# Moving eight adaLN modulation weight groups into the convolution stage, and rearranging the final RMS norm of an encoder layer

### What is the reference?

```python
def _trunk_layer(x, c, ...):
    mod = jax.nn.silu(c) @ w_ada + b_ada
    sh1, sc1, gt1, sh2, sc2, gt2 = [m[:, None, :] for m in jnp.split(mod, 6, axis=-1)]
    h = _rmsnorm(x, norm1_g) * (1 + sc1) + sh1
    proj = h @ w_in                       # q, k, v, glu_in, gates g_a, g_b
    ...                                   # sliding-window attention -> y_a
    y_b, new_conv = _conv_module(glu_in, prev, dw_w, dw_b, conv_ln_g, conv_ln_b, w_conv_out)
    x = x + gt1 * ((g_a * y_a + g_b * y_b) @ w_out)
    h2 = _rmsnorm(x, norm2_g) * (1 + sc2) + sh2
    gate, up = jnp.split(h2 @ w_ffn_up, 2, axis=-1)
    x = x + gt2 * ((jax.nn.silu(gate) * up) @ w_ffn_down)
    return x, new_k, new_v, new_conv      # then y = rmsnorm(x, final_g)
```

### Which lines change?

The eight groups of `w_ada` move up in the list of loads and are computed inside the convolution loop of super-tile 0, one group after each channel block, in banks 6 and 7 of PSUM. The sums and the sums of squares for the convolution's layer norm are issued in two loops in place of one. The final norm writes its unused squares into `hT` in place of a region of `poolt`; its nine tiles still follow all of FFN down in program order. FFN down counts its PSUM banks by itself.

```diff
-        def mod_scalars(q, which):
+        def mod_scalars(q, which, gis=(0, 1), bank_fn=None):
             gvec = 0 if q < 3 else 1
-            for gi in range(2):
+            for gi in gis:
...
-                    b = next_bank()
+                    b = (bank_fn or next_bank)()
...
-        def mod_rows(which):
-            for gi in range(2):
+        def mod_rows(which, gis=(0, 1), bank_fn=None):
+            for gi in gis:
...
+            if s_ == 0:
+                for c0 in (2048, 2560, 3072, 3584, 4096, 4608, 5120, 5632):
+                    wplan_add(plain_group(w_ada, c0))
             wplan_add(plain_group(w_in, 4608)); wplan_add(plain_group(w_in, 5120))
             wplan_add(plain_group(w_co, 0)); wplan_add(plain_group(w_co, 512))
-            if s_ == 0:
-                wplan_add(plain_group(w_ada, 2048)); wplan_add(plain_group(w_ada, 2560))
-            if s_ == 0:
-                for q in (3, 4):
-                    wplan_add(plain_group(w_ada, q * 1024))
-                    wplan_add(plain_group(w_ada, q * 1024 + 512))
             wplan_add(plain_group(w_o, 0)); wplan_add(plain_group(w_o, 512))
...
-            if s_ == 0:
-                wplan_add(plain_group(w_ada, 5120)); wplan_add(plain_group(w_ada, 5632))
...
                 if c + 1 < 8:
                     build_diag(c + 1, 0)
                     build_diag(c + 1, 1)
+                if s_ == 0:
+                    mb = [0]
+
+                    def bank67():
+                        mb[0] += 1
+                        return 6 + (mb[0] % 2)
+                    item = [(mod_rows, 0, 0), (mod_rows, 0, 1), (mod_scalars, 3, 0), (mod_scalars, 3, 1),
+                            (mod_scalars, 4, 0), (mod_scalars, 4, 1), (mod_rows, 1, 0), (mod_rows, 1, 1)][c]
+                    if item[0] is mod_rows:
+                        mod_rows(item[1], gis=(item[2],), bank_fn=bank67)
+                    else:
+                        mod_scalars(item[1], {3: 3, 4: 2}[item[1]], gis=(item[2],), bank_fn=bank67)
                 for bi, (o0, o1, z0, u0) in enumerate(cblocks):
...
+            for c in range(8):
+                for bi, (n0, n1) in enumerate(nb_c):
+                    w_ = n1 - n0
                     qi_ = yi[0] % 4
                     yi[0] += 1
...
-            if s_ == 0:
-                mod_rows(0)
-
-            if s_ == 0:
-                mod_scalars(3, 3)
-                mod_scalars(4, 2)
...
-            if s_ == 0:
-                mod_rows(1)
...
+            junkr = Res(tag + "junk").inherit(*h2res)
+
+            def final_norm(t):
...
+                act.op(lambda: nc.scalar.activation(out=hT[:, 0, 0:1024], in_=X1[:, t, :], func=AF.Square, accum_out=ss),
+                       reads=[x1res[t]], writes=[junkr, rstat])
+                act.op(lambda: nc.scalar.activation(out=sd, in_=ss, func=AF.Sqrt, scale=1.0 / D, bias=epsT[:, 0:1]),
+                       reads=[res("epsT")], writes=[rstat])
+                dve.op(lambda: nc.vector.reciprocal(out=rs_, in_=sd), writes=[rstat])
+                yi_ = t % 2
+                dve.op(lambda: nc.vector.scalar_tensor_tensor(out=ystage[yi_][:, :], in0=X1[:, t, :], scalar=rs_, in1=fgrow[:, :],
+                                                              op0=ALU.mult, op1=ALU.mult),
+                       reads=[x1res[t], rstat, res("fgrow")], writes=[ysr[yi_]])
...
+                out_evs.append(sp.dma([(dst, ystage[yi_][:, :])], reads=[ysr[yi_]]))
+            s12b = [0]
...
-                        b = next_bank()
+                        s12b[0] = (s12b[0] + 1) % 8
+                        b = s12b[0]
...
+            if True:
+                for t in range(8):
+                    final_norm(t)
+            final_norm(8)
...
-            sqb3 = cv_.v(36864, [D], BF16)
-            sq3r = mk(tag + "sq3")
...
-                act.op(lambda t=t, ss=ss: nc.scalar.activation(out=sqb3, in_=X1[:, t, :], func=AF.Square, accum_out=ss),
-                       reads=[x1res[t]], writes=[sq3r, rstat])
...
-            prev_h2res = h2res
+            prev_h2res = h2res + [junkr]
```

More of the change, by code:

```diff
@@ L1232, in build_program @@
             tgi = [0]
+            if s_ == 0:
+                ysr = [Res("ystage0").inherit(res("bgtrep")), Res("ystage1").inherit(res("bgtrep"))]
+            junkr = Res(tag + "junk").inherit(*h2res)
+            def final_norm(t):
+                k = nctr[0] % 16
+                nctr[0] += 1
+                ss = stat[:, 0, k:k + 1]
+                sd = stat[:, 1, k:k + 1]
+                rs_ = stat[:, 2, k:k + 1]
+                rstat = res(f"stat{k}")
+                act.op(lambda: nc.scalar.activation(out=hT[:, 0, 0:1024], in_=X1[:, t, :], func=AF.Square, accum_out=ss),
[7 more added lines that the diff above has]
+                       reads=[x1res[t], rstat, res("fgrow")], writes=[ysr[yi_]])
+                if t < 8:
+                    dst = yp[1024 * s_ + 128 * t:1024 * s_ + 128 * t + 128, :]
+                else:
+                    dst = ys[128 * s_:128 * s_ + 128, :]
+                out_evs.append(sp.dma([(dst, ystage[yi_][:, :])], reads=[ysr[yi_]]))
+            s12b = [0]
             for ch in range(2):
@@ L1250, in build_program @@
                                 reads=[tmpgr[i_], x1res[t]], wadd=[x1res[t]])
+                        if ch == 1 and kh == 1 and t >= 1 and False:
+                            final_norm(t - 1)
                     wdone()
+            if True:
+                for t in range(8):
+                    final_norm(t)
+            final_norm(8)
             STAGE_MARKS.append((f"{s_}:S13", pe.cnt, act.cnt, dve.cnt, pool.cnt))
-            if s_ == 0:
-                ysr = [Res("ystage0").inherit(res("bgtrep")), Res("ystage1").inherit(res("bgtrep"))]
-            sqb3 = cv_.v(36864, [D], BF16)
-            sq3r = mk(tag + "sq3")
[L1258 to L1264, removed]
-                act.op(lambda t=t, ss=ss: nc.scalar.activation(out=sqb3, in_=X1[:, t, :], func=AF.Square, accum_out=ss),
-                       reads=[x1res[t]], writes=[sq3r, rstat])
[L1267 to L1278, removed]
-            prev_h2res = h2res
+            prev_h2res = h2res + [junkr]
         for ev in out_evs:
```

### Where does the old version spend its time?

How to read it: one execution, slowest core, us unless ns; L and a number is a source line. 1 busy time by engine, 2 the same in 40 slices (tenths; PEclk the granted TensorE clock), 3 DMA queues, 4 the chain that set the end, 5 groups by cost and what they waited for, 6 DMA issues and landing times.

```text
span 2422.9 us, 33026 instructions; the slowest of 8 cores (2403.9 to 2422.9 us)
## 1 busy us (share of the span) xinstructions
PE 1899.9 (78%) x11064; PEld 950.1 (39%) x11064; DVE 753.7 (31%) x1774; ACT 606.5 (25%) x1599; POOL 431.4 (18%) x439
## 2 busy tenths in 40 slices
PE   0378999898975626899872879998989856689995
PEld 0243335454532312455331523354555323245542
DVE  2413443122223413322224134431222234332223
ACT  1413444110134103211014134441111341231102
POOL 0002332100000303110340023321000003311142
PEclk9995555999997857999985955559999978889998
DMA  7630000522001291455544300005220012445542
GB/s 172 124 61 19 1 1 1 72 36 40 1 1 28 37 187 19 54 69 70 90 76 152 59 17 1 1 2 72 36 42 1 1 20 33 113 53 69 65 74 89
DMA packets 126056, 124.79 MB, mean 52 GB/s; under 512 B 3710, under 2 KB 117502, under 8 KB 125627
## 3 DMA queue, kind: packets, MB, share of 16 engines
q0 software_dynamic: 114800, 83.65, 24.8%
q1 hardware_dynamic: 11091, 39.03, 4.7%
HBM read 193.76 MB, written 11.36 MB: 85 GB/s over the span
## 4 chain that ended last, share of the span: by engine, by line
PE 70%; DMA 9%; DVE 7%; ACT 5%; issue 4%; POOL 2%; SPq 1%; DVEq 0%; POOLq 0%; ACTq 0%
PE psum_all L1210 14%; PE psum_all L349 14%; PE psum_all L1004 11%; PE psum_all L1239 7%; PE psum_all L939 6%; PE psum_all L757 3%; PE psum_all L811 3%; PE psum_all L741 3%; DMA wsl<-w_ada 2%; PE psum_all L744 2%; PE psum_all L840 2%; ACT poolt L513 1%; DMA poolt<-maskc 1%; ACT poolt L1090 1%; POOL poolt L794 1%
## 5 line engine op out<-in xcount | busy, mean ns | idle before, releaser
L1210 PE MATMUL psum_all<-hT,wsl 128*128 128x512 bf16 (+1 forms) x2112 | 345.6, 327 | 0.0
L349 PE MATMUL psum_all<-hT,wsl 128*128 128x512 bf16 (+2 forms) x1248 | 221.9, 343 | 68.3 <-ACT poolt L1075 39.0
L1004 PE MATMUL psum_all<-poolt 128*128 128x512 bf16 x1488 | 254.4, 334 | 17.6 <-DVE poolt L993 17.6
L1210 PEld LDWEIGHTS psum_all<-hT,wsl 128*128 128x128 bf16 x2112 | 177.8, 98 | 167.6 <-issue 2.7
L794 POOL TENSOR_TENSOR poolt<-poolt 128x512 bf16<-128x512 f32 (+1 forms) x160 | 159.0, 994 | 312.9 <-DVE poolt L793 263.0
L783 ACT ACTIVATE poolt<-psum_all,poolt 128x257 f32<-128x257 f32 (+1 forms) x320 | 145.5, 460 | 216.8 <-DVE poolt L773 205.7
L1004 PEld LDWEIGHTS psum_all<-poolt 128*128 128x128 bf16 x1488 | 132.3, 98 | 139.6 <-issue 23.2
L771 DVE TENSOR_REDUCE poolt<-psum_all 128x1 f32<-128x257 f32 (+1 forms) x320 | 116.8, 406 | 216.7 <-PE psum_all L757 216.7
L349 PEld LDWEIGHTS psum_all<-hT,wsl 128*128 128x128 bf16 x1248 | 110.8, 102 | 178.4 <-issue 88.9
L1239 PE MATMUL psum_all<-wsl,poolt 128*128 128x512 bf16 x792 | 172.9, 382 | 2.7 <-DMA wsl<-w_dn 2.7
L349 PE MATMUL psum_all<-poolt,wsl 128*128 128x512 bf16 (+1 forms) x768 | 129.4, 332 | 49.1 <-ACT poolt L1090 49.1
(11 more groups left out here) (140 smaller groups left out, 2170.0 us busy)
## 6 DMA issues: line engine op xcount, KB each, us to landing
wsl<-w_up POOLq DMA_DIRECT2D x44, 512.0 KB, 7.0
poolt<-xp SPq DMA_DIRECT2D x34, 512.0 KB, 7.3
wsl<-w_in POOLq DMA_DIRECT2D x14, 1024.0 KB, 9.5
wsl<-w_ada POOLq DMA_DIRECT2D x12, 1024.0 KB, 14.2
wsl<-w_dn POOLq DMA_DIRECT2D x8, 1408.0 KB, 11.2
wsl<-w_in POOLq DMA_DIRECT2D x16, 512.0 KB, 7.6
yp<-ystage SPq DMA_DIRECT2D x16, 512.0 KB, 2.7
wsl<-w_ao POOLq DMA_DIRECT2D x4, 1024.0 KB, 9.2
```

Of the source, the lines that this page charges most:

```text
L349: fns.append(lambda kc=kc, bi=bi, n0=n0, n1=n1, fc=fc, bs=bs: nc.tensor.matmul(banks[bs[bi]][:, 0:n1 - n0], lhsT=lhsT_fn(kc, fc), rhs=rhs_ ...
L1004: fns = [lambda bi=bi, o0=o0, o1=o1, z0=z0, k=k, k0=k0, h_=h_, c=c, bs=bs: nc.tensor.matmul(banks[bs[bi]][:, 0:o1 - o0], lhsT=dg31[h_][:, ...
L1210: pe.group([lambda kc=kc, bk=bk, c0=c0, n0=n0, n1=n1: nc.tensor.matmul(banks[bk][:, 0:n1 - n0], lhsT=v[:, kc, c0:c0 + 128], rhs=hT[:, kc, ...
```

### What were the times without the change?

| what | value |
|---|---|
| median of 3 runs | 2424.14 us |
| profiled execution, its own time | 2424.42 us |
| its span, slowest core (all: 2403.9 to 2422.9) | 2422.9 us |
| TensorE matmul busy | 1899.9 us (78%) |
| VectorE / ScalarE / GpSimd busy | 753.7 / 606.5 / 431.4 us |
| the chain that ended last: PE, DMA, DVE | 70%, 9%, 7% of the span |

### What was predicted before the run?

Super-tile 0 was taken as bound by weight loads where the change acts, the receiving convolution by TensorE. Sum: 2424 - 56 - 21 - 9 + 25 + 10 = 2373 us, between 2358 and 2388 us.

### What happened to the run time?

The kernel now needs 1.7% less time.

The changed kernel takes 2385.07 us (median of 10 runs) against 2427.07 us for the kernel before in the same series: a ratio of 0.9831, 95% interval 0.9817 to 0.9845, so 42 us or 1.7% less.

The account below looks back on a forecast made before the run.

Parts of the forecast that it names:

- the way to a slower kernel that the forecast named: In the convolution, loads don't keep up, all the idle time comes along, plus VectorE's stalls: about 2430 us.
- The saving ahead of FFN up: Super-tile 0, output projections' end to FFN up: 140.15 us shrinks to super-tile 1's 84 us, so 56 us go.
- The saving ahead of FFN down: Super-tile 0, before FFN down: another 19.2 us go, and about 2 us of a slow start behind it.
- a slow start behind it: At the start of FFN down in super-tile 0: about 2 us were expected to go.
- The cost in the convolution: Super-tile 0's convolution takes in the eight groups: 25 us of their work plus 10 us of waits for PSUM evictions.
- The two named terms: In the convolution: 25 us for four gate and four shift or scale groups; 10 us of waits, 2.5 us for each of four.
- The split statistics loop: Sums and sums of squares for the convolution's layer norm, issued in two loops: counted as nothing.
- The final norm: After FFN down, first scaling follows the last eviction: about 4.5 us saved in each super-tile, 9 us in all.
- the stores were taken to set the pace unchanged: In the final norm, behind the earlier first scaling, its stores set the pace as before.
- a gain of over 2%: Whole kernel faster by over 2%: chance 0.57.
- a change within 2%: Whole kernel within 2% of the time before: chance 0.41.

### Why was the prediction right, and which terms were off?

**The main cause.** The kernel went from 2427.07 to 2385.07 us. The gain is that TensorE no longer stands idle for modulation weights. The two stretches where the eight groups stood shrank by 73.0 us together, and the convolution, which took the groups in, grew by 40.4 us. In the old places a group used its 1 MB of weights for 1 to 8 us of matmuls, and TensorE then waited for the next load (20.8, 10.6, 6.0 and 5.0 us ahead of four of the first six groups, on the profiled core), since a slot is loaded again only when its group is done. In the convolution there are over 15 us of matmuls ahead of each group, and no group waits for weights; the way to a slower kernel that the forecast named, loads that don't keep up there, did not come about. Two runs show it from both sides. With all the matmuls left in the old places, but two loads in place of eight (the groups then multiply by the same columns), the stretch ahead of FFN up fell from 138.4 to 101.2 us and the kernel already took 0.9818 of the time before; the whole change took 0.9831. And in the new place, seven of the eight loads left out changed the convolution stage from 191.3 to 191.8 us, that is, not at all. With the groups moved and nothing else changed, the ratio was 0.9842, so the other parts of the change together added next to nothing.

**The saving ahead of FFN up: right.** The forecast laid the two super-tiles side by side and expected the first to become as long as the second, 56 us less. It fell from 138.4 to 84.1 us (medians of four cores), 54.3 us less, and on core 3 both super-tiles then took 83.30 us.

**The saving ahead of FFN down: right but for 2 us.** The 19 us gap closed (18.5 us to none). Only some 7 us of it was waiting for loads: with one load in place of two 11.8 us stayed, nearly all of it matmuls, which the move carries into the convolution. The 2 us that were added for a slow start behind it were read from one core; over four cores FFN down took 85.6 us before and after.

**The cost in the convolution: right in kind, 5 us too small.** The forecast had 25 us of matmuls and 10 us in which the shift and scale groups wait for VectorE, 35 us in all; it measured 40.4 us. The two named terms were good: on core 3, TensorE spent 20.7 us in the four gate groups and 13.8 us in the four shift and scale groups, 9.3 us of that waiting. The step that failed is that the cost of a wait was taken to end with the wait. Behind each of those groups the granted clock fell (0.57 to 0.67 over the next 4 us, on core 3, where it is 1.00 behind a gate group) and the next convolution step took 17.1 to 17.5 us in place of 15.78 us, together 6 us. With the evictions put ahead of the diagonal build, the waits of 2.2 us shrank to 0.3 us, the clock over the stage rose from 0.95 to 0.99 and the stage lost 13.4 us, so the lower clock goes with the wait. Behind the first of these groups the clock fell after a stretch of 3.1 us with TensorE busy for 0.94 us; the steps behind the gate groups, which leave no such stretch, were not slowed. The Trainium skill, TensorE: Matmul & The Clock Gate, section "A second HAM failure mode: psum-queue depth-cycling", describes a kernel whose TensorE idles briefly and often between groups of matmuls as it cycles through PSUM banks, and loses throughput as its clock falls and recovers between bursts. This trace agrees, with one 2.16 us wait for a bank ahead of each slow step.

**The split statistics loop, counted as nothing: it cost 3.5 us.** The change also issues the sums and the sums of squares for the convolution's layer norm in two loops. With the groups moved and the old single loop kept, the kernel took 187.8 us from the convolution's start to the gate projection, the whole change 191.3 us. ScalarE's four buffers for squares fill while TensorE takes the plain sums first; it stood still for 5.49 us in place of 1.81 us. In the sum this is hidden by luck: the last gate group runs while ScalarE finishes the last channel block and starts the squares, a gain of about 4 us that was not forecast either, that the old loop keeps and the split one gives back.

**The final norm: half of the forecast.** It was to save 4.5 us in each super-tile, because the first scaling (VectorE multiplies a tile by its norm and by the final weights, and the store of the tile follows) would come right behind the last eviction of FFN down. It does: it starts 0.94 us after the start of that eviction, in place of 5.41 us. At the end of the kernel this saved 3.9 us (26.8 to 22.9 us behind the last matmul). In super-tile 0 it saved 0.6 us by the medians (core 3 was 3.6 us faster, core 1 1.1 us faster, cores 0 and 2 were 0.5 and 0.7 us slower), though the first scaling began as much earlier. The step that failed is that the stores were taken to set the pace unchanged. The chain that ended last, on core 0 of the kernel before, has there (the short issue steps between are left out)

```profile
1247.87 1.29 DVE ystage L1271
1249.23 5.22 DMA yp<-ystage
1254.55 1.29 DVE ystage L1271
```

and that of the changed kernel, same core,

```profile
1219.01 2.20 DVE ystage L1254
1221.28 9.20 DMA yp<-ystage
1230.57 1.30 DVE ystage L1254
```

The first store took 8.0 to 9.2 us on cores 0 to 2 in place of 5.2 to 5.6, and 8.16 us on core 3 in place of 6.69. It lands while a weight group of the next super-tile is loaded (on core 0 the DMA engines' share is 0.98 during this store and 1.13 in the kernel before, against about 0.6 during the first store of super-tile 1), and the third scaling waits for its buffer. In super-tile 1, where no weights follow, the first store took 2.6 to 2.7 us in both kernels. On all four cores the store lands 9.2 to 11.5 us after the weight load is issued, whether it was issued 4.8 us behind that load (before) or 1.2 us (after). So starting earlier there is mostly given back as a longer store. That the weights cause the slow store was read from the traces and not tried by itself.

**The sum.** 2373 us was forecast and 2385 us measured, inside the range. The misses add up: 5 us in the convolution, 5 us in the final norm, 2 us in each of the stretches ahead of FFN up and inside FFN down, about 14 us on the four cores; the slowest core moved by some 5 us more than they did, and the kernel before took 2427 us in this series, 3 us more than the sum began from. The gain was put at 51 us and came to 42 us, or 1.7%, so a gain of over 2%, which had been thought the likelier (0.57), did not come; a change within 2% had 0.41.

### What carries over to other kernels?

Small groups that each need a large load belong into a stage that has more arithmetic per load than the load takes (here 15.8 us of matmuls for a load that lands 9.0 us after its issue, the median on core 3); the counterpart of the stage that lacks them, in the same trace, tells the saving to a few us. In the new place, look at the order on the engine that evicts them: an eviction queued behind a 2 us build holds TensorE with two banks, and the lower clock behind the wait cost two thirds as much again (6 us beside 9.3 us here). When a loop is split so that the consumer of a few buffers starts on them later, their producer stands still for longer (ScalarE 5.49 us in place of 1.81 us here).

### What did the runs show of the hardware that was not expected?

- Behind a wait of 2.16 us between two runs of 16 tiny matmuls the granted clock fell: 1.00 while the wait lasted, 0.57 on average over the next 4 us (between the levels of 1.2 and 2.4 GHz), 1.00 after. With 0.28 us in its place the clock was 0.99 over the whole stage.
- Eight loads of 1 MB beside a full TensorE cost it nothing: steps behind a gate group took 15.78 us with the eight loads and with one, and the stage 191.3 and 191.8 us.
- VectorE's first scaling in the final norm (two operands from SBUF) took 2.18 us, and 1.28 us for every other; on core 3 an addition of GpSimd ran beside its first half (1223.37 to 1224.52 us against a start at 1223.41 us in super-tile 0). The Trainium skill, GPSIMD Engine Reference, section "8. Key points", says that GpSimd shares its SBUF interfaces with VectorE and contends with instructions that have two SBUF inputs; these rows agree, with 0.9 us.
